# The down projection of a decoder step: weights unsplit and stationary, the result turned at the end

## Chip, cores, metric

One Trainium2 chip, all 8 cores of it. Each core runs the same program on its own 64 rows of the prompt and its own sample row; the cores exchange nothing. The metric is the device time of the slowest core in microseconds.

## What is computed

One inference step of a decoder layer (model width 1024, 512 prompt rows, 8 sample rows): stick-breaking attention beside a state-space group, an output projection, cross-attention into 256 memory tokens, and a gated MLP with a causal convolution of width 3. The change is in the MLP, which comes last, and in the final norm:

```python
def _conv_ffn(h, prev, w_gate, w_up, conv_w, conv_b, w_down):     # D_FF = 2816
    gate_in = h @ w_gate
    buf = jnp.concatenate([prev, gate_in], axis=1)
    conv = conv_b
    for j in range(CONV_W):
        conv = conv + conv_w[j] * buf[:, j:j + t]
    return (jax.nn.gelu(conv) * (h @ w_up)) @ w_down, buf[:, -(CONV_W - 1):]
...
x = x + f                       # in _layer: f is the result above, h = _rmsnorm(x, g_ffn)
y_prompt = _rmsnorm(yp, g_final)
```

All of it is in float32.

## The kernel before

Weights come from HBM in blocks of 128 x 1024 float32 (512 KB), numbered n = 0 to 123 in the order of use. SP loads them in that order: `load_block(n)` waits until the block that last held the slot of n has been used, then issues one DMA. There are 6 slots of the ring `w_raw` and, from the block n = 30 (w_out) on, 15 more (EXTRA) in memory of finished stages (`h_under`, `cmat`, `memx`, `x_under`, `k_after`, `v_after`). The list `extra` says for each which semaphores must be reached before its first load. Since SP issues in order, a load that waits for its slot holds up all later ones. The order from there is w_out, w_mq, w_mo (n = 50 to 57), with eight blocks of the memory values (MV_AT) between them, then from N_FF = 58 the MLP.

A block is used in one of two ways. A DIRECT block is a float32 stationary operand as it was loaded: `direct(n, ...)` waits for the block once (`wait_raw`), then runs over 8 slices of 128 columns, with 68 moving columns (this core's rows). It loads each slice whole (128x128) where n is odd and below N_FF, or in two strips of 64 (`tiled`, L750). In the trace each float32 product is two weight loads (PEld) and two matmuls (PE): 32 matmuls for a block in strips, 16 for a whole one. A SPLIT block is cut into a rounded part (`high`, ScalarE, L1115) and the rest (`low`), and three fp32r products make up for one; `w_pair` keeps three pairs, two in `w_hi`/`w_lo` (which lie over `w_under`) and one in `w_third` (over `mt_u2`).

The MLP runs over 22 tiles of 128 features. FF_ORDER is gate t, up t, down t-2 for each t, then the last two downs. Gate and up are DIRECT, in strips, with the weights stationary. On VectorE `read_tile` scales both results, `first_taps` does two taps of the convolution and `multiply` the product with the other branch; ScalarE does the third tap and GELU. The down blocks are SPLIT. ScalarE rounds them (`high`), VectorE makes the rest (`low_of_down`, L1832), `multiply` also splits the activation (L1823, L1825), and `down` (L968) holds the activation stationary (128x65) and streams the weights as two halves of 512 columns, three products each (`wide_three`, L616 to L618). The result, 65 rows of 1024, builds up in two PSUM banks over all 22 tiles. `residual_rows` (L961) starts the sum with x itself, by eight float32 products with the identity (L965).

At the end ScalarE squares the two halves straight from PSUM as each is done (L1357, L1360), takes the inverse root, and VectorE scales the rows (L1847), which SP stores.

Of the kernel before, what the change touches and what calls it, by code (L numbers as in the profile page):

```python
# [15 lines left out]
F32 = mybir.dt.float32  # L16
# [7 lines left out]
P = 128  # L24
# [46 lines left out]
for _t in range(FT + LAG):  # L71
# [3 lines left out]
        FF_ORDER.append(("down", _t - LAG))  # L75
N_END = N_FF + len(FF_ORDER)
FF_AT = {key: N_FF + i for i, key in enumerate(FF_ORDER)}
SPLIT = tuple(range(N_U, N_Q)) + tuple(range(N_MK, N_GLU)) + MV_AT + \
    tuple(FF_AT["down", t] for t in range(FT))
DIRECT = tuple(n for n in range(N_END) if n not in SPLIT)  # L80
RING = 6
EARLY, LATE = 7, 8
EXTRA = EARLY + LATE
N_WIDE = N_OUT

_widths = dict(g_mix=8, lam_re=PAIRS, lam_im=PAIRS, log_dt=PAIRS, g_mem_q=8, g_mem_kv=8, g_ffn=8,
               g_sb=4, g_ssm=4, b_glu=4, conv_w0=FT, conv_w1=FT, conv_w2=FT, conv_b=FT, sb_bias=HEADS,
# [29 lines left out]
def build(nc, xT, memT, wblk, cols_d, bc_d, dskip_d, consts_d, pages_d, kpool, vpool, kmem, vmem,  # L117
# [4 lines left out]
    def sem(name):  # L122
        return ctx.enter_context(nc.semaphore(name))

    def sbuf(name, shape, dt=F32):
        return ctx.enter_context(nc.sbuf_tensor(name, shape, dt))
# [4 lines left out]
    with ctx:  # L131
# [95 lines left out]

        a_ff = cube(u2flat, 640 + (KT + 2) * S, 3, OUTS)
        sq_mix = cube(u2flat, 640 + (KT + 2) * S + 3 * OUTS, AT, S)
        a_hi = sbuf("a_hi", [P, 3, OUTS], F32R)  # L230
        a_lo = sbuf("a_lo", [P, 3, OUTS], F32R)

        end_rows = qre[0:OUTS, :, :, :].rearrange("p k i g -> p (k i g)")
        g_rows, y_rows = end_rows[:, 0:D], end_rows[:, D:2 * D]
# [41 lines left out]
        hi_done = sem("hi_done")  # L276
        dve_lo = sem("dve_lo")
        pool_lo = sem("pool_lo")
        ff_lo = sem("ff_lo")
        split_done = sem("split_done")  # L280
        direct_done = sem("direct_done")
        h_hi_done = sem("h_hi_done")
# [88 lines left out]
        conv_done = sem("conv_done")  # L371
        ff_gelu = sem("ff_gelu")
        a_made = sem("a_made")
        a_rounded = sem("a_rounded")
        a_split = sem("a_split")
        g_loaded = sem("g_loaded")
        y_half = sem("y_half")
        y_root = sem("y_root")
        y_scaled = sem("y_scaled")

# [27 lines left out]
        def place(c):  # L408

            return slice(NW * (c % 4), NW * (c % 4 + 1))  # L410
# [9 lines left out]
        extra += [(k_after[:, i, :], [(o_read, 4), (k_stored, 16)]) for i in range(2)]  # L420
        extra += [(v_after[:, i, :], [(o_read, 4), (v_stored, 16)]) for i in range(2)]

        def slot_of(n):
            i = (n - N_WIDE) % (RING + EXTRA)
            if n < N_WIDE:
                return n % RING
            return RING + i if i < EARLY else i - EARLY if i < EARLY + RING else i

        def raw(n):
            i = slot_of(n)  # L430
            return w_raw[:, i, :] if i < RING else extra[i - RING][0]
# [4 lines left out]
        def wait_raw(eng, n):  # L436
            eng.wait_ge(raw_loaded[slot_of(n)], 16 * loads_of(n))

        def w_pair(n):

            s = SPLIT.index(n)
            i = s % 2 if n < N_MK else (s - SPLIT.index(N_MK)) % 3
            return (w_hi[:, i, :], w_lo[:, i, :]) if i < 2 else (w_third[:, 0, :], w_third[:, 1, :])

        def wait_low(eng, n, half=2):

            s = SPLIT.index(n)
            if n < N_K:
                eng.wait_ge(dve_lo, 2 * s + half if s < 2 else s + 3)
            elif n >= N_FF:  # L450
                eng.wait_ge(ff_lo, s - SPLIT.index(FF_AT["down", 0]) + 1)
            else:
                eng.wait_ge(pool_lo, s - N_K + 1)

# [98 lines left out]
        def _(pool):  # L553
# [45 lines left out]
            for tail in (om_flat[:, KT * S:], probT_flat[:, 2 * MH * S:]):  # L599
                ins = nc.gpsimd.memset(tail, 0.0)  # L600
            ins.then_inc(tails_zeroed, 1)
            for n in SPLIT[SPLIT.index(N_MK) + 2:SPLIT.index(FF_AT["down", 0])]:
                low(n)


# [1 line left out]
        def _(pe):  # L607
# [7 lines left out]
            def wide_three(out, stationary, moving, first, last):  # L615
                pe.matmul(out, stationary[0], moving[0], start=first, stop=False, skip_group_check=True)  # L616
                pe.matmul(out, stationary[0], moving[1], start=False, stop=False, skip_group_check=True)  # L617
                return pe.matmul(out, stationary[1], moving[0], start=False, stop=last, skip_group_check=True)  # L618
# [339 lines left out]
                                        skip_group_check=True)  # L958
                ins.then_inc(om_done, 1)

            def residual_rows():  # L961

                pe.wait_ge(x_added, 4)
                for kt in range(KT):
                    pe.matmul(pj[0:OUTS, kt // 4, P * (kt % 4):P * (kt % 4 + 1)], x_own[:, kt, HALO:HALO + OUTS], ident,  # L965
                              start=(kt % 4 == 0), stop=False, skip_group_check=True)

            def down(n, t):  # L968
                wait_low(pe, n)
                pe.wait_ge(a_split, t + 1)  # L970
                for b in range(2):
                    half = slice(512 * b, 512 * (b + 1))
                    ins = wide_three(pj[0:OUTS, b, :], (a_hi[:, t % 3, :], a_lo[:, t % 3, :]),
                                     tuple(w[:, half] for w in w_pair(n)), False, t == FT - 1)
                    if b == 0 and t == FT - 1:
                        ins.then_inc(y_half, 1)
                ins.then_inc(split_done, 1)

            pe.wait_ge(acc_zeroed, 1)
# [100 lines left out]
            for kind, t in FF_ORDER:  # L1082
                n = FF_AT[kind, t]
                if kind == "gate":
                    if t >= 4:
                        pe.wait_ge(gate_done, t - 3)
                    direct(n, aux[:, t % 4, 0:NW], h_flat, 3 if t == 0 else 0)
                    if t == 0:
                        pe.wait_ge(own_reduced, 2)
                        column_sums(aux[:, 3, :], own_sums, own_summed)  # L1090
                elif kind == "up":
                    if t >= 2:
                        pe.wait_ge(up_read, t - 1)
                    direct(n, pj[:, 2 + t % 2, 0:NW], h_flat)
                else:
                    if t == 0:
                        residual_rows()
                    down(n, t)


        @block.scalar
        def _(act):
            order = Order(act, act_order)

            def high(s):
                n = SPLIT[s]
                wait_raw(act, n)
                third = SPLIT.index(N_MK) + 2
                if s == third:

                    act.wait_ge(y_done, 1)
                elif s >= 2:

                    act.wait_ge(split_done, s - 1 if s < third else s - 2)
                nc.scalar.activation(w_pair(n)[0], raw(n), ACT.Copy).then_inc(hi_done, 1)  # L1115
# [228 lines left out]
                                     ACT.Gelu_apprx_tanh).then_inc(ff_gelu, 1)  # L1344

            for t in range(FT):
                if t >= 1:
                    high(SPLIT.index(FF_AT["down", t - 1]))
                last_tap(t)
                if t >= 1:  # L1350
                    open_gate(t - 1)
            high(SPLIT.index(FF_AT["down", FT - 1]))
            open_gate(FT - 1)
            nc.scalar.preload_act_table_set("natural_log_exp_and_others")

            act.wait_ge(y_half, 1)
            order.done(nc.scalar.activation(y_square, pj[0:OUTS, 0, :], ACT.Square, accum_out=y_stat[:, 0:1]))  # L1357
            order.done(nc.scalar.activation(y_stat[:, 1:2], y_stat[:, 0:1], ACT.Copy, scale=1.0 / D, bias=EPS))
            act.wait_ge(split_done, len(SPLIT))
            order.done(nc.scalar.activation(y_square, pj[0:OUTS, 1, :], ACT.Square, accum_out=y_stat[:, 2:3]))  # L1360
            order.done(nc.scalar.activation(y_stat[:, 3:4], y_stat[:, 2:3], ACT.Ln, scale=1.0 / D,
                                            bias=y_stat[:, 1:2]))
            nc.scalar.activation(y_stat[:, 3:4], y_stat[:, 3:4], ACT.Exp, scale=-0.5).then_inc(y_root, 1)
# [3 lines left out]
        def _(dve):  # L1367
# [447 lines left out]
            def multiply(t):  # L1815

                dve.wait_ge(ff_gelu, t + 1)
                tt(a_ff[:, t % 3, :], up[:, t % 2, outs], conv[:, t % 2, outs], ALU.mult).then_inc(a_made, 1)
                dve.wait_ge(a_made, t + 1)
                if t >= 3:  # L1820

                    dve.wait_ge(split_done, SPLIT.index(FF_AT["down", t - 3]) + 1)
                nc.vector.tensor_copy(a_hi[:, t % 3, :], a_ff[:, t % 3, :]).then_inc(a_rounded, 1)  # L1823
                dve.wait_ge(a_rounded, t + 1)
                tt(a_lo[:, t % 3, :], a_ff[:, t % 3, :], a_hi[:, t % 3, :].bitcast(F32), ALU.subtract).then_inc(  # L1825
                    a_split, 1)

            def low_of_down(t):
                n = FF_AT["down", t]
                dve.wait_ge(hi_done, SPLIT.index(n) + 2)  # L1830
                hi, lo = w_pair(n)
                tt(lo, raw(n), hi.bitcast(F32), ALU.subtract).then_inc(ff_lo, 1)  # L1832

            for t in range(FT):
                read_tile(t)
                if t >= 1:
                    low_of_down(t - 1)
                    multiply(t - 1)
                first_taps(t)
            low_of_down(FT - 1)  # L1840
            multiply(FT - 1)

            dve.wait_ge(y_root, 1)
            dve.wait_ge(g_loaded, 16)
            for b in range(2):
                half = slice(512 * b, 512 * (b + 1))
                stt(out=y_rows[:, half], in0=pj[0:OUTS, b, :], scalar=y_stat[:, 3:4], in1=g_rows[:, half], op0=ALU.mult,  # L1847
                    op1=ALU.mult).then_inc(y_scaled, 1)


# [116 lines left out]
```

## Time and profile before

| | us |
|---|---|
| median of 3 runs | 367.9 |
| lowest and highest run | 366.92, 393.57 |
| the profiled execution | 369.07 |
| its span on the slowest core (core 2) | 367.0 |
| spans of all cores | 360.2 to 367.0 |
| PE busy on core 2 | 326.8 |

The rows further down come from the profiled execution, on core 2 where no other is named. Times count from the start of that core's span. PE is the matmuls, PEld the weight loads that run beside them, DVE is VectorE, ACT ScalarE, SPq the queue that issues the loads. In a timeline a row merges instructions in sequence: start, length from the first start to the last end, line, output and input, shapes, count. The end of a matmul in the trace lies after the start of the next, so the time that a group takes is read from its start to the start of the next group. In the chain of waits a row is a piece of the chain that ended last: start, length, what ran ("issue": the engine waited for nothing that the profile shows).

### The profile page before, as it was taken

How to read it: one execution, taken by the hardware profiler on the slowest of the kernel's cores; microseconds unless marked ns; L12 is line 12 of the kernel's file. 1: busy time of each engine (PE TensorE's matmuls, PEld its weight loads, DVE VectorE, ACT ScalarE, POOL GpSimd, SP SyncE). 2: the span in 40 equal slices, each digit the busy share in tenths (PEclk: the TensorE clock that was granted, in tenths of full speed). 3: DMA queues.
4: the chain of work that ended last, by engine and by line, in shares of the span. 5: the costliest groups of instructions: out<-in, count | busy, mean ns of one | idle time of the engine just before them, and what ended most of it. 6: DMA issues, size and time to landing. Idle time of an engine off the chain costs nothing.

```text
span 367.0 us, 9824 instructions; the slowest of 8 cores (360.2 to 367.0 us)
## 1 busy us (share of the span) xinstructions
PE 326.8 (89%) x4262; PEld 291.5 (79%) x4262; DVE 210.7 (57%) x534; ACT 149.5 (41%) x293; POOL 68.0 (19%) x49
## 2 busy tenths in 40 slices
PE   6699987899779775999999999999978999998892
PEld 4689987799769775998999999789967777776661
DVE  2889599499999954342361220130072776775573
ACT  4878635511551164656441112121051535343333
POOL 3000522212154014563350224000000000000000
PEclk9699998999969955999999999999996999999998
DMA  7991138301113294967982999970899899999801
GB/s 166 313 320 60 29 88 246 138 20 57 58 25 91 102 303 135 255 219 215 316 295 75 308 321 333 331 293 6 267 292 329 271 315 326 339 334 313 304 6 31
DMA packets 25031, 75.68 MB, mean 206 GB/s; under 512 B 5096, under 2 KB 7288, under 8 KB 24604
## 3 DMA queue, kind: packets, MB, share of 16 engines
q1 hardware_dynamic: 24668, 74.00, 63.4%
q0 software_dynamic: 320, 1.05, 1.1%
q8 instruction: 34, 0.56, 0.6%
q14 instruction: 9, 0.07, 0.1%
HBM read 73.13 MB, written 0.87 MB: 202 GB/s over the span
## 4 chain that ended last, share of the span: by engine, by line
PE 69%; DVE 21%; issue 5%; DMA 2%; ACT 2%; SPq 0%; DVEq 0%
PE aux L753 13%; PE pj L753 11%; PE pj L616 5%; PE pj L610 5%; PE pj L611 5%; PE pj L612 5%; PE pj L617 5%; PE pj L618 5%; DMA w_raw<-in 2%; DVE states L1574 2%; PE aux L935 2%; PE pj L803 2%; DVE states L1575 1%; DVE states L1567 1%; DVE turns L1532 1%
## 5 line engine op out<-in xcount | busy, mean ns | idle before, releaser
L560 POOL TENSOR_TENSOR w_lo<-w_raw,w_hi 128x1024 fp32r<-128x1024 f32 x17 | 41.6, 2447 | 106.8 <-ACT w_hi L1115 106.8
L610 PE MATMUL pj<-h_hi,w_hi 128*128 128x260 f32 x128 | 38.7, 302 | 8.6 <-DVE w_lo L1423 4.7
L1115 ACT ACTIVATE w_hi<-w_raw 128x1024 fp32r<-128x1024 f32 x25 | 26.4, 1054 | 33.2 <-PE pj L618 17.0
L611 PE MATMUL pj<-h_lo,w_hi 128*128 128x260 f32 x128 | 37.6, 294 | 0.0
L612 PE MATMUL pj<-h_hi,w_lo 128*128 128x260 f32 x128 | 37.6, 294 | 0.0
L610 PEld LDWEIGHTS pj<-h_hi,w_hi 128*128 128x128 f32 x128 | 25.8, 202 | 10.5 <-issue 5.3
L611 PEld LDWEIGHTS pj<-h_lo,w_hi 128*128 128x128 f32 x128 | 25.7, 201 | 0.0
L612 PEld LDWEIGHTS pj<-h_hi,w_lo 128*128 128x128 f32 x128 | 25.7, 200 | 0.0
L1335 ACT ACTIVATE mt_u<-mt_u 128x3 f32<-128x3 f32 x22 | 4.5, 206 | 49.5 <-DVE mt_u L1801 49.5
L753 PE MATMUL pj<-h_own,w_raw 128*64 128x68 f32 (+1 forms) x320 | 17.1, 242 | 5.3 <-issue 5.3
L753 PEld LDWEIGHTS pj<-h_own,w_raw 128*64 128x64 f32 (+1 forms) x320 | 15.6, 153 | 6.1 <-issue 5.7
L616 PE MATMUL pj<-w_hi,h_hi 128*128 128x256 f32 x64 | 18.0, 281 | 0.0
L618 PE MATMUL pj<-w_hi,h_lo 128*128 128x256 f32 x64 | 18.0, 281 | 0.0
L617 PE MATMUL pj<-w_lo,h_hi 128*128 128x256 f32 x64 | 18.0, 281 | 0.0
L1803 DVE TENSOR_TENSOR acc<-pj,rinv_own 128x68 f32<-128x68 f32 x22 | 5.0, 229 | 21.3 <-PE pj L753 21.3
L753 PEld LDWEIGHTS aux<-h_own,w_raw 128*64 128x64 f32 (+1 forms) x336 | 15.0, 145 | 2.6 <-issue 1.7
L753 PE MATMUL aux<-h_own,w_raw 128*64 128x68 f32 (+1 forms) x336 | 16.4, 233 | 0.5 <-DVE h_own L1742 0.5
L610 PE MATMUL pj<-m_hi,w_hi 128*128 128x256 f32 x48 | 14.8, 307 | 0.0
L616 PE MATMUL pj<-w_hi,a_hi 128*65 128x512 f32 x30 | 12.9, 429 | 1.4 <-DVE a_lo L1825 1.4
L611 PE MATMUL pj<-m_lo,w_hi 128*128 128x256 f32 x48 | 14.0, 291 | 0.0
L612 PE MATMUL pj<-m_hi,w_lo 128*128 128x256 f32 x48 | 14.0, 291 | 0.0
L1667 DVE TENSOR_TENSOR states<-pj,rinv_m 128x256 f32<-128x256 f32 x8 | 3.4, 424 | 18.1 <-PE pj L612 11.1
(380 smaller groups left out, 930.3 us busy)
## 6 DMA issues: line engine op xcount, KB each, us to landing
w_raw<-in SPq DMA_DIRECT2D x57, 512.0 KB, 11.0
h_under<-in SPq DMA_DIRECT2D x20, 512.0 KB, 10.8
x_under<-in SPq DMA_DIRECT2D x16, 512.0 KB, 10.8
memx<-in SPq DMA_DIRECT2D x10, 512.0 KB, 12.5
k_after<-in SPq DMA_DIRECT2D x8, 512.0 KB, 12.6
v_after<-in SPq DMA_DIRECT2D x8, 512.0 KB, 12.7
cmat<-in SPq DMA_DIRECT2D x6, 512.0 KB, 11.9
x<-in SPq DMA_DIRECT2D x4, 520.0 KB, 10.0
```

What stands on the lines that cost most here:

```text
L560: nc.gpsimd.tensor_tensor(lo, raw(n), hi.bitcast(F32), ALU.subtract).then_inc(pool_lo, 1)
L610: pe.matmul(out, s_hi, m_hi_, start=first, stop=False)
L611: pe.matmul(out, s_hi, m_lo_, start=False, stop=False)
L612: ins = pe.matmul(out, s_lo, m_hi_, start=False, stop=last)
L616: pe.matmul(out, stationary[0], moving[0], start=first, stop=False, skip_group_check=True)
L617: pe.matmul(out, stationary[0], moving[1], start=False, stop=False, skip_group_check=True)
L618: return pe.matmul(out, stationary[1], moving[0], start=False, stop=last, skip_group_check=True)
L753: ins = pe.matmul(out[r:r + strip, 0:S], stationary[:, r:r + strip], moving[:, 0:S], start=first, stop=last, skip_group_check=True)
L803: ins = pe.matmul(bank[group(q), at_:at_ + OC + 1], stationary, moving, start=(a == 0 and i == 0 and term == 0), stop=(a == AT - 1 and i = ...
L935: ins = pe.matmul(bank, qm[:, o, f, :], keys[:, f, :], start=(o + dd == 0), stop=(o + dd == 2), skip_group_check=True)
L1115: nc.scalar.activation(w_pair(n)[0], raw(n), ACT.Copy).then_inc(hi_done, 1)
L1574: nc.vector.tensor_tensor_scan(sr[:, c], r4, sr[:, c], 0.0, ALU.mult, ALU.add)
```

## The change

The down blocks become DIRECT. `down` holds the weight block stationary, as eight whole 128x128 slices, and streams the unsplit activation (65 columns). The result is then feature-major, 128 features by 65 rows in eight places of two PSUM banks. The splits of weights and activation, the semaphores for them and `residual_rows` leave. At the end VectorE adds each half of the result to x (`x_own`, feature-major as well), PE turns it by four transposes per half into the banks `aux`, and squares and scaling read those. The split buffers are not needed once the last memory values are done: w_under (4 blocks) and the part of mt_u2 under the third pair (2) become six weight slots (LAST), first filled by n = 70 to 75. The slots before are used as before up to n = 69; then the six, then all 27 in turn.

```diff
-SPLIT = tuple(range(N_U, N_Q)) + tuple(range(N_MK, N_GLU)) + MV_AT + \
-    tuple(FF_AT["down", t] for t in range(FT))
+SPLIT = tuple(range(N_U, N_Q)) + tuple(range(N_MK, N_GLU)) + MV_AT
-EARLY, LATE = 7, 8
-EXTRA = EARLY + LATE
+EARLY, LATE, LAST = 7, 8, 6
+EXTRA = EARLY + LATE + LAST
+FIRST_RING = list(range(RING, RING + EARLY)) + list(range(RING)) + list(range(RING + EARLY, RING + EARLY + LATE))
+TURN = 19
+RING_OF_ALL = FIRST_RING[TURN:] + FIRST_RING[:TURN] + list(range(RING + EARLY + LATE, RING + EXTRA))
+SLOTS = [n % RING for n in range(N_WIDE)] + FIRST_RING + FIRST_RING[:TURN] + \
+    list(range(RING + EARLY + LATE, RING + EXTRA))
+while len(SLOTS) < N_END:
+    SLOTS += RING_OF_ALL
...
+        split_used = len(SPLIT)
+        extra += [(w_under[:, i, :], [(split_done, split_used - 2)]) for i in (1, 3)]
+        extra += [(mt_u2[:, 1024 * i:1024 * (i + 1)], [(split_done, split_used - 1)]) for i in range(2)]
+        extra += [(w_under[:, i, :], [(split_done, split_used)]) for i in (0, 2)]
...
-            def residual_rows():
-
-                pe.wait_ge(x_added, 4)
-                for kt in range(KT):
-                    pe.matmul(pj[0:OUTS, kt // 4, P * (kt % 4):P * (kt % 4 + 1)], x_own[:, kt, HALO:HALO + OUTS], ident,
-                              start=(kt % 4 == 0), stop=False, skip_group_check=True)
-
             def down(n, t):
-                wait_low(pe, n)
-                pe.wait_ge(a_split, t + 1)
-                for b in range(2):
-                    half = slice(512 * b, 512 * (b + 1))
-                    ins = wide_three(pj[0:OUTS, b, :], (a_hi[:, t % 3, :], a_lo[:, t % 3, :]),
-                                     tuple(w[:, half] for w in w_pair(n)), False, t == FT - 1)
-                    if b == 0 and t == FT - 1:
+
+                wait_raw(pe, n)
+                if t == 0:
+                    pe.wait_ge(x_added, 4)
+                pe.wait_ge(a_made, t + 1)
+                for c in range(KT):
+                    ins = pe.matmul(pj[:, c // 4, place(c)][:, 0:OUTS], raw(n)[:, P * c:P * (c + 1)], a_ff[:, t % 3, :],
+                                    start=(t == 0 and c % 4 == 0), stop=(t == FT - 1), skip_group_check=True)
+                    if c == 3 and t == FT - 1:
                         ins.then_inc(y_half, 1)
-                ins.then_inc(split_done, 1)
+                ins.then_inc(direct_done, 1)
+
+            def turn_result(b):
+                pe.wait_ge(y_added, b + 1)
+                for kt in range(4):
+                    ins = pe.transpose(aux[0:OUTS, b, P * kt:P * (kt + 1)], x_own[:, 4 * b + kt, HALO:HALO + OUTS], ident)
+                ins.then_inc(y_turned, 1)
...
+            for b in range(2):
+                turn_result(b)
...
             for t in range(FT):
-                if t >= 1:
-                    high(SPLIT.index(FF_AT["down", t - 1]))
                 last_tap(t)
...
-            act.wait_ge(y_half, 1)
-            order.done(nc.scalar.activation(y_square, pj[0:OUTS, 0, :], ACT.Square, accum_out=y_stat[:, 0:1]))
+            act.wait_ge(y_turned, 1)
+            order.done(nc.scalar.activation(y_square, aux[0:OUTS, 0, :], ACT.Square, accum_out=y_stat[:, 0:1]))
...
             def multiply(t):
 
                 dve.wait_ge(ff_gelu, t + 1)
+                if t >= 3:
+
+                    dve.wait_ge(direct_done, DIRECT.index(FF_AT["down", t - 3]) + 1)
                 tt(a_ff[:, t % 3, :], up[:, t % 2, outs], conv[:, t % 2, outs], ALU.mult).then_inc(a_made, 1)
-                dve.wait_ge(a_made, t + 1)
...
-                nc.vector.tensor_copy(a_hi[:, t % 3, :], a_ff[:, t % 3, :]).then_inc(a_rounded, 1)
-                dve.wait_ge(a_rounded, t + 1)
-                tt(a_lo[:, t % 3, :], a_ff[:, t % 3, :], a_hi[:, t % 3, :].bitcast(F32), ALU.subtract).then_inc(
-                    a_split, 1)
-
-            def low_of_down(t):
...
+            for b in range(2):
+                if b == 0:
+                    dve.wait_ge(y_half, 1)
+                else:
+                    dve.wait_ge(direct_done, len(DIRECT))
+                result = x_own[:, 4 * b:4 * b + 4, HALO:HALO + OUTS]
+                tt(result, own(pj[:, b, :], OUTS), result, ALU.add).then_inc(y_added, 1)
```

## Rows read from the trace of the kernel before

**Rows 1.** Span and granted clock of the slowest core.

```profile
core 2: 367.0 us, clock 0.941
```

**Rows 2.** The page, parts 1 and 3: PE's busy time; the instruction queue's packets.

```profile
PE 326.8 (89%) x4262; PEld 291.5 (79%) x4262; DVE 210.7 (57%) x534; ACT 149.5 (41%) x293; POOL 68.0 (19%) x49
...
q8 instruction: 34, 0.56, 0.6%
```

**Rows 3.** Waits from 262 us to the end: total, times, longest, in us.

```profile
PE pj L753 <- issue: 7.0, 4, 3.3
...
PE pj L616 <- DVE a_lo L1825: 1.4, 2, 0.8
```

**Rows 4.** The chain of waits from 230 us on, core 2.

```profile
247.43 0.45 PE aux L952 x4
...
272.95 0.53 PE pj L753 x17
273.48 3.33 issue
...
277.98 3.61 PE pj L965 x16
...
333.24 1.65 issue
...
341.91 1.69 issue
```

**Rows 5.** Windows: busy time of each engine, PE clock, DMA share, GB/s.

```profile
245.00:257.00 12.00, 10.67 (x116) 10.15 (x115) 0.53 (x1) 1.80 (x8) 0.00 (x0) 1.00 0.08 16
...
276.80:283.40 6.60, 6.59 (x39) 5.46 (x39) 2.48 (x8) 0.18 (x1) 0.00 (x0) 0.57 1.02 347
283.40:347.00 63.60, 59.56 (x1155) 45.15 (x1156) 43.12 (x144) 26.17 (x64) 0.00 (x0) 1.00 0.97 319
347.00:361.40 14.40, 12.94 (x196) 8.56 (x190) 9.95 (x32) 7.13 (x16) 0.00 (x0) 1.00 0.05 14
```

**Rows 6.** Timeline of SP: two loads merged, the second of them held up.

```profile
230.92 24.85 SPq L482 DMA_DIRECT2D v_after<-in  x2
```

**Rows 7.** Timeline of PE, one tile: gate, up, down, next gate.

```profile
290.48 1.17 PE L753 MATMUL aux<-h_own,v_after 128*64 128x68 f32 x32
...
291.48 1.12 PE L753 MATMUL pj<-h_own,h_under 128*64 128x68 f32 x32
...
292.53 0.45 PE L616 MATMUL pj<-w_hi,a_hi 128*65 128x512 f32 x1
...
294.06 1.17 PE L753 MATMUL aux<-h_own,cmat 128*64 128x68 f32 x32
```

**Rows 8.** The chain of waits of core 0.

```profile
275.50 1.89 PE pj L965 x16
```

**Rows 9.** Timeline of PE in w_mo: whole (x16), then strips and whole merged (x48).

```profile
258.36 2.00 PE L753 MATMUL pj<-turns,cmat 128*128 128x68 f32 x16
260.29 3.10 PE L753 MATMUL pj<-turns,h_under 128*64 128x68 f32 x48
263.32 3.10 PE L753 MATMUL pj<-turns,memx 128*64 128x68 f32 x48
```

**Rows 10.** Timeline of the end.

```profile
360.70 0.59 ACT L1357 ACTIVATE qre<-pj 65x512 f32<-65x512 f32 x1 [1.24 <-PE pj L618]
...
360.96 0.40 PE L618 MATMUL pj<-w_hi,a_lo 128*65 128x512 f32 x1
...
361.65 0.59 ACT L1360 ACTIVATE qre<-pj 65x512 f32<-65x512 f32 x1
...
362.93 1.41 DVE L1847 SCALAR_TENSOR_TENSOR qre<-pj,y_stat,qre 65x512 f32<-65x512 f32 x2 [3.30 <-ACT y_stat L1363]
```

**Rows 11.** An add of a half to x (by line), and transposes (timeline).

```profile
L1748 DVE TENSOR_TENSOR x_own<-pj,x_own x2: 442/442/442, 260.4 to 266.5; 128x272 f32<-128x272 f32 x2
64.55 1.69 PE L674 MATMUL aux<-consts,states 128*128 128x128 f32 x14
```

More of the change, by code:

```diff
@@ L229, in build @@
         sq_mix = cube(u2flat, 640 + (KT + 2) * S + 3 * OUTS, AT, S)
-        a_hi = sbuf("a_hi", [P, 3, OUTS], F32R)
-        a_lo = sbuf("a_lo", [P, 3, OUTS], F32R)
         end_rows = qre[0:OUTS, :, :, :].rearrange("p k i g -> p (k i g)")
@@ L278, in build @@
         pool_lo = sem("pool_lo")
-        ff_lo = sem("ff_lo")
         split_done = sem("split_done")
@@ L373, in build @@
         a_made = sem("a_made")
-        a_rounded = sem("a_rounded")
-        a_split = sem("a_split")
         g_loaded = sem("g_loaded")
         y_half = sem("y_half")
+        y_added = sem("y_added")
+        y_turned = sem("y_turned")
         y_root = sem("y_root")
@@ L421, in build @@
         extra += [(v_after[:, i, :], [(o_read, 4), (v_stored, 16)]) for i in range(2)]
+        split_used = len(SPLIT)
+        extra += [(w_under[:, i, :], [(split_done, split_used - 2)]) for i in (1, 3)]
+        extra += [(mt_u2[:, 1024 * i:1024 * (i + 1)], [(split_done, split_used - 1)]) for i in range(2)]
+        extra += [(w_under[:, i, :], [(split_done, split_used)]) for i in (0, 2)]
         def slot_of(n):
[L424 to L427, printed above, removed]
+            return SLOTS[n]
         def raw(n):
@@ L449, in wait_low @@
                 eng.wait_ge(dve_lo, 2 * s + half if s < 2 else s + 3)
-            elif n >= N_FF:
-                eng.wait_ge(ff_lo, s - SPLIT.index(FF_AT["down", 0]) + 1)
             else:
@@ L601, in _ @@
             ins.then_inc(tails_zeroed, 1)
-            for n in SPLIT[SPLIT.index(N_MK) + 2:SPLIT.index(FF_AT["down", 0])]:
+            for n in SPLIT[SPLIT.index(N_MK) + 2:]:
                 low(n)
@@ L1095, in _ @@
                 else:
-                    if t == 0:
-                        residual_rows()
                     down(n, t)
+            for b in range(2):
+                turn_result(b)
         @block.scalar
@@ L1351, in _ @@
                     open_gate(t - 1)
-            high(SPLIT.index(FF_AT["down", FT - 1]))
             open_gate(FT - 1)
             nc.scalar.preload_act_table_set("natural_log_exp_and_others")
-            act.wait_ge(y_half, 1)
-            order.done(nc.scalar.activation(y_square, pj[0:OUTS, 0, :], ACT.Square, accum_out=y_stat[:, 0:1]))
+            act.wait_ge(y_turned, 1)
+            order.done(nc.scalar.activation(y_square, aux[0:OUTS, 0, :], ACT.Square, accum_out=y_stat[:, 0:1]))
             order.done(nc.scalar.activation(y_stat[:, 1:2], y_stat[:, 0:1], ACT.Copy, scale=1.0 / D, bias=EPS))
-            act.wait_ge(split_done, len(SPLIT))
-            order.done(nc.scalar.activation(y_square, pj[0:OUTS, 1, :], ACT.Square, accum_out=y_stat[:, 2:3]))
+            act.wait_ge(y_turned, 2)
+            order.done(nc.scalar.activation(y_square, aux[0:OUTS, 1, :], ACT.Square, accum_out=y_stat[:, 2:3]))
             order.done(nc.scalar.activation(y_stat[:, 3:4], y_stat[:, 2:3], ACT.Ln, scale=1.0 / D,
@@ L1817, in multiply @@
                 dve.wait_ge(ff_gelu, t + 1)
+                if t >= 3:
+                    dve.wait_ge(direct_done, DIRECT.index(FF_AT["down", t - 3]) + 1)
                 tt(a_ff[:, t % 3, :], up[:, t % 2, outs], conv[:, t % 2, outs], ALU.mult).then_inc(a_made, 1)
-                dve.wait_ge(a_made, t + 1)
-                if t >= 3:
-                    dve.wait_ge(split_done, SPLIT.index(FF_AT["down", t - 3]) + 1)
-                nc.vector.tensor_copy(a_hi[:, t % 3, :], a_ff[:, t % 3, :]).then_inc(a_rounded, 1)
-                dve.wait_ge(a_rounded, t + 1)
-                tt(a_lo[:, t % 3, :], a_ff[:, t % 3, :], a_hi[:, t % 3, :].bitcast(F32), ALU.subtract).then_inc(
-                    a_split, 1)
-            def low_of_down(t):
[L1829 to L1832, printed above, removed]
             for t in range(FT):
@@ L1836, in _ @@
                 if t >= 1:
-                    low_of_down(t - 1)
                     multiply(t - 1)
                 first_taps(t)
-            low_of_down(FT - 1)
             multiply(FT - 1)
+            for b in range(2):
[5 more added lines that the diff above has]
+                tt(result, own(pj[:, b, :], OUTS), result, ALU.add).then_inc(y_added, 1)
             dve.wait_ge(y_root, 1)
@@ L1846, in _ @@
                 half = slice(512 * b, 512 * (b + 1))
-                stt(out=y_rows[:, half], in0=pj[0:OUTS, b, :], scalar=y_stat[:, 3:4], in1=g_rows[:, half], op0=ALU.mult,
+                stt(out=y_rows[:, half], in0=aux[0:OUTS, b, :], scalar=y_stat[:, 3:4], in1=g_rows[:, half], op0=ALU.mult,
                     op1=ALU.mult).then_inc(y_scaled, 1)
```

## Prediction

> **What bounds the kernel now.** I read the spans of the cores first: core 2 is the slowest, 367.0 us [rows 1], where the fastest takes 360.2. The profiled execution took 369.07 us, so 2.1 us lie around the span; the median of the runs shown, 367.9 us, is 1.2 us lower. The sum below is a difference within this execution, and I add it to the median. The page's first part has PE busy for 89% of the span [rows 2], so the question is what PE does in the stage that the change touches, from the first gate block to the end.
>
> The waits of that stage come next. PE never waits there for a weight to land. It waits for DVE's split of the activation, 1.4 us in two waits, and it loses 7.0 us, in up blocks, to "issue", time in which it waits for nothing that the profile shows [rows 3]. The chain of waits places these: the first, 3.33 us, splits a single up block after 17 of its 32 matmuls [rows 4]. A weight block is waited for before its first matmul, not in the middle, so that is no weight. The page has a queue for instructions with 34 packets [rows 2]; 2 x 4262 PE instructions over 34 packets are 251 each, and the losses lie about one packet's worth of instructions apart or a multiple of it. I read them as PE's own code arriving late behind the weights: they stop when the weights do.
>
> The windows say the same of the DMA: it is full from 283 to 347 us (share 0.97), nearly silent afterwards (0.05) while PE runs on to 361.4, and idle from 245 to 257 us (0.08) [rows 5]. There SP sits before a load for the slot of the first w_mo block [rows 6]. So weights are ahead of PE, and **the stage is paced by PE**, tile by tile. One tile is gate 1.00 us (290.48 to 291.48), up 1.05 (to 292.53) and down 1.53 (to 294.06): 3.58 us [rows 7]. The clock matters once: after the first stall core 2 ran at half clock (0.57 over 276.8 to 283.4 us [rows 5]), and the eight residual products of L965 took 3.61 us [rows 4] where core 0, without the dip, took 1.89 [rows 8].
>
> **The down block itself.** Before: two halves of three matmuls with 512 moving columns, 1.53 us. After: eight products with a whole 128x128 F32 stationary and 65 moving columns, each of them two loads and two matmuls, 16 pairs. The trace has this form: odd w_mo blocks are 16 pairs of 128x128 with 68 columns. One takes 1.93 us from its start to the next block's (258.36 to 260.29), and a whole block with a strip block takes 3.03 (260.29 to 263.32), so the strip block ahead of a whole one costs 1.10, switch included [rows 9]. Do 65 columns make it shorter than 68? L952 has the same stationary with 96 columns and needs 0.45 us for four [rows 4], 0.11 each, no more than the 0.12 of 1.93/16. So columns don't set it, the load does. I take 1.93. The lower bound is 16 x 0.11 = 1.8; the upper is the same with the 0.10 to 0.15 us of switch beside it counted again, 2.05. The gain of 0.40 us per block has the wrong sign: 22 x (1.93 - 1.53) = **+8.8 us** (bounds +5.9 and +11.4). Strips of 64, as gate and up use, do a whole block's work in 1.00 to 1.05 us [rows 7]; the change doesn't use them.
> The Trainium skill (TensorE: Matmul & The Clock Gate, LDWEIGHTS) makes the load cost columns/1.2 ns, whatever streams after it, which speaks against this change. That is 107 ns for 128, 1.71 us for 16, and with it alone the term would be 22 x 0.18 = +4.0; the rows of w_mo, gaps included, decide.
>
> **L965 goes.** Eight residual products, 3.61 us here, 1.89 at full clock. The half-clock stretch was caused by the stall ahead of it, and that stall stays (no PE instruction before it changes). It then falls on the first down block, which doubles. So I take **-1.9 us**; bounds -3.6 and -1.7.
>
> **The split goes.** ACT's rounding (L1115) and DVE's L1832, L1823 and L1825 leave, 22 times each. Both engines have room (PE is the one busy in every window), so this is worth only the two waits at the end, where down 20 and 21 wait for DVE: **-1.4 us** [rows 3]. Afterwards multiply(21) still has down 19 and down 20, 3.9 us, as cover; its chain (read of up, two taps, GELU, product) is shorter than that, so no new wait. The wait in multiply moves to direct_done of the down three tiles earlier, which is long past.
>
> **The end.** Before, the last matmul ends at 360.96 + 0.40 = 361.36 and the scaling starts at 362.93, 1.57 us later [rows 10]. After, PE has turn_result(0) behind down 21 in order; DVE's add of half 0 (0.44, as L1748 [rows 11]) has been done under down 21. Four transposes at 0.12 (L674: 14 in 1.69 us [rows 11]) with 0.28 of latency: ACT's first Square can start 0.5 us after the last matmul. From the first Square to the second is 0.95 (360.70 to 361.65), from there to the scaling 1.28 [rows 10]. The add and transposes of half 1 hide under the first Square. 0.5 + 0.95 + 1.28 = 2.75 against 1.57: **+1.2 us** (bounds 0.8, with the first Square fully overlapped, and 2, if each step waits for the last).
>
> **Six more slots.** Blocks 70 to 75 go there, released by the last three memory_values, so SP no longer stands for 24.85 us [rows 6] and the silent window is filled. A block is 0.524 MB / 319 GB/s = 1.64 us [rows 5]; six are 9.9 us, so weights end near 337 instead of 347. As PE waits for no weight this is worth nothing by itself. If that cover were gone, the most it could be worth is the same 9.9 us. mv_out and the load of g_rows, behind these loads on SP, go out earlier; nobody waits for them until the end.
>
> **Code.** The stalls are the open term. Per tile PE gets 64 + 64 + 32 = 160 instructions where it had 64 + 64 + 12 = 140 (load and matmul counted apart). A packet of 251 lasts 251/140 x 3.58 = 6.4 us before, 251/160 x 3.98 = 6.2 after: not much less. But a packet that holds only one down block is shorter (one down plus some 220 strip instructions at 0.016 us: 5.4 us; with two downs 6.9), and there will be more of those: 1.57 downs per packet on average, down from 1.79, so some 43% of the packets against 21%. The late stalls of 1.65 and 1.69 us [rows 4] are of that size. With the DMA full to 337 us, 8 packets: 3.5 x 1.6 = 5.6; before, after the first stall, 7.0 - 3.3 = 3.7. I take the difference, **+1.9 us**; bounds -3.7 (all late ones gone, as the DMA is full for less time) and +5 (each of some ten packets half a microsecond later still).
> The Trainium skill (Runtime: NRT & Kernel Launch, Instruction fetch mechanics) has code fetched in blocks of 256 instructions while the block before runs, its cost mostly hidden. The packet size agrees with the 251; that it is hidden doesn't, by the 7.0 us of "issue".
>
> **Sum.** 8.8 - 1.9 - 1.4 + 1.2 + 1.9 = +8.6 us; 367.9 + 8.6 = **376.5 us**. A change of 2% (7.4 us: 360.5 or 375.3) is about what a measurement of this kernel can tell from none.
>
> **Rivals.** (A, the forecast) PE paces, whole blocks cost 1.93, stalls a little longer: 373.5 to 379.5; its middle lies just beyond 2%.
> (B) The stalls shrink. Weights end 10 us sooner and the silent window takes traffic from the stage; for it speaks that no loss of PE is seen once the DMA is silent, against it that the stage still begins with a full DMA and the fast strip blocks. Without the late ones 367.9 + 8.8 - 1.9 - 1.4 + 1.2 - 3.7 = 370.9; without any (-7.0), 367.6. No change by 2%.
> (C) The stalls grow with the extra instructions, or the dip of the clock reaches more of them and lands on load-paced blocks: +5 instead of +1.9, and another 1.9: 380 to 382.
> (D) Other side, faster: whole blocks are paced by their 65 columns and not by their loads. Then a block does what a strip block does, 1.05 us: 22 x (1.05 - 1.53) = -10.6, and 367.9 - 10.6 - 1.9 - 1.4 + 1.2 = 355. It decides from 1.63 us per block downwards (1.53 + 2.1/22), and is past 2% from 1.3. The w_mo rows speak against it, as does the 96-column row.
>
> **Chances.** A 0.52, B 0.24, C 0.17, D 0.07. A lies about two thirds beyond 375.3; so faster by over 2% 0.07, within 2% 0.41, slower by over 2% 0.52. The range 369 to 382 leaves out D, the end of B (no stall at all) and what lies past C. A's own is 373.5 to 379.5.
>
> **What would show it.** Right: a tile's period of 3.98 us between stalls, down starts 1.93 before the next gate; no PE wait for a weight; DMA share near 1 through 245 to 257 us and silent from about 337; no L965; 2.7 to 2.8 us from the last matmul to the scaling. Wrong: a down block under 1.6 us; PE waiting for w_raw or for a_made; or an "issue" total in the stage far from 9 us, which is the term I trust least.

## The result and the profile after

| us | before | after |
|---|---|---|
| median of 10 runs each | 367.89 | 376.4 |
| median without those at a lower clock (8 and 7 runs) | 367.5 | 374.95 |
| ratio of these, 95% interval | | 1.020, 1.0154 to 1.0245 |
| the profiled execution, span of its slowest core | 369.07, 367.0 (core 2) | 374.85, 372.8 (core 0) |

In some executions of any of these kernels the cores of one die run at a lower granted clock and the time is some per cent longer, so every time from here on is a median of the others.

The change makes the kernel slower by 2.0%, 7.4 us. That it is slower is clear, but the interval (5.7 to 9.0 us) lies around the 2% that I took as the bound of what a measurement can tell. The forecast was +8.6 us, 376.5.

The page after, the rows that answer to [rows 2]:

```profile
PE 331.7 (89%) x4474; PEld 312.1 (84%) x4474; DVE 178.3 (48%) x470; ACT 128.7 (35%) x271; POOL 68.0 (18%) x49
...
q8 instruction: 35, 0.57, 0.7%
```

DVE and ACT lose 32 and 21 us of work, and it buys no more than the two waits for the split: PE, which paces the stage, has 212 matmuls more. The instruction queue has one packet more.

PE's timeline after, one tile (gate, up, down, next gate), against [rows 7]:

```profile
278.85 1.17 PE L756 MATMUL aux<-h_own,x_under 128*64 128x68 f32 x32
279.85 1.12 PE L756 MATMUL pj<-h_own,x_under 128*64 128x68 f32 x32
280.89 2.00 PE L971 MATMUL pj<-mt_u,x_under 128*128 128x65 f32 x16
282.82 1.17 PE L756 MATMUL aux<-h_own,k_after 128*64 128x68 f32 x32
```

Gate 1.00, up 1.04, down 1.93: 3.97 us where it was 3.58. The down block makes the difference.

PE's waits from 262 us to the end, against [rows 3]:

```profile
PE pj L756 <- issue: 6.6, 3, 2.8
...
PE aux L756 <- issue: 1.4, 3, 0.6
...
PE pj L971 <- issue: 1.0, 1, 1.0
```

The wait for DVE's split is gone and no weight is waited for. "Issue" is 9.0 us on this core. The chain of waits has the four longest of these losses:

```profile
273.52 2.78 issue
...
302.80 0.96 issue
...
310.05 1.59 issue
...
324.85 2.28 issue
```

They end at 276.30, 303.76, 311.64 and 327.13 us. The trace also records each packet of the instruction queue: packets landed at 274.79, 302.32, 310.46 and 325.75 us, 1.2 to 1.5 us before these ends. On all eight cores together the weight loads have 39 gaps of over 0.25 us between 270 and 350 us. Every one ends 0.9 to 1.6 us after such a landing, and on each core they lie 125 or 126 weight loads apart, or a multiple of that. So this "issue" is PE's own code arriving late, which the prediction had argued from positions alone.

SP's timeline and the windows, against [rows 6] and [rows 5] (in the windows PE clock, DMA share and GB/s are the last three columns):

```profile
232.37 0.91 SPq L485 DMA_DIRECT2D w_under<-in  x2
242.01 1.03 SPq L485 DMA_DIRECT2D mt_u<-in  x2
244.87 1.02 SPq L485 DMA_DIRECT2D w_under<-in  x2
245.93 9.88 SPq L485 DMA_DIRECT2D v_after<-in  x2
```

```profile
245.00:257.00 12.00, 10.67 (x117) 10.15 (x115) 0.56 (x1) 1.84 (x8) 0.00 (x0) 1.00 0.94 306
...
283.00:337.00 54.00, 47.70 (x948) 45.34 (x946) 13.20 (x70) 8.22 (x36) 0.00 (x0) 1.00 0.97 318
337.00:347.00 10.00, 10.00 (x193) 9.65 (x192) 2.90 (x16) 1.37 (x6) 0.00 (x0) 1.00 0.01 2
```

The six slots do what they should: the silence of 245 to 257 us is filled (0.94), and the weights end at 337 us, ten earlier. PE then still has 29 us of work left.

The end, against [rows 10]:

```profile
362.27 3.74 PE L971 MATMUL pj<-mt_u,k_after 128*128 128x65 f32 x32
...
366.48 0.59 ACT L1357 ACTIVATE qre<-aux 65x512 f32<-65x512 f32 x1 [3.39 <-PE aux L980]
...
367.43 0.59 ACT L1360 ACTIVATE qre<-aux 65x512 f32<-65x512 f32 x1
...
368.71 1.41 DVE L1842 SCALAR_TENSOR_TENSOR qre<-aux,y_stat,qre 65x512 f32<-65x512 f32 x2 [2.24 <-ACT y_stat L1363]
```

The last matmul ends at 362.27 + 3.74 = 366.01; 0.47 us to the first Square, 0.95 to the second, 1.28 to the scaling: 2.70 us where it was 1.57.

### The profile page after: what moved, and what is told of

Read it like the earlier page. It is cut to its first block, busy times and chain, and to the rows that moved or that the text cites. A ratio compares the mean times of both kernels' runs of the same rounds, so it can differ in the third digit from the quotient of the medians.

```text
span 372.8 us, 10140 instructions; the slowest of 8 cores (367.1 to 372.8 us)
## 1 busy us (share of the span) xinstructions
PE 331.7 (89%) x4474; PEld 312.1 (84%) x4474; DVE 178.3 (48%) x470; ACT 128.7 (35%) x271; POOL 68.0 (18%) x49
## 4 chain that ended last, share of the span: by engine, by line
PE 70%; DVE 20%; issue 5%; DMA 2%; ACT 2%; SPq 0%; DVEq 0%
PE aux L756 13%; PE pj L971 11%; PE pj L756 11%; PE pj L613 5%; PE pj L615 5%; PE pj L614 5%; DMA w_raw<-in 2%; PE pj L619 2%; DVE states L1574 2%; PE pj L621 2%; PE pj L620 2%; PE aux L938 2%; PE pj L806 1%; DVE states L1575 1%; DVE states L1567 1%
## 5 line engine op out<-in xcount | busy, mean ns | idle before, releaser
L1118 ACT ACTIVATE w_hi<-w_raw 128x1024 fp32r<-128x1024 f32 x20 | 21.1, 1056 | 33.5 <-PE pj L621 17.3
L1801 DVE TENSOR_TENSOR mt_u<-aux,mt_u 128x68 f32<-128x68 f32 x22 | 5.0, 228 | 42.4 <-PE aux L756 42.4
L756 PE MATMUL pj<-h_own,w_raw 128*64 128x68 f32 (+1 forms) x320 | 16.2, 237 | 4.4 <-issue 4.4
L715 PE MATMUL aux<-mt_u,x_under 128*128 128x128 f32 x64 | 9.7, 315 | 4.3 <-DVE scratch L1564 4.3
## 6 DMA issues: line engine op xcount, KB each, us to landing
v_after<-in SPq DMA_DIRECT2D x6, 512.0 KB, 10.5
```

Source lines behind the costliest of these rows:

```text
L715: ins = pe.matmul(aux[:, part, P * r:P * (r + 1)], w2[:, k, :], u2[:, k, 0:NCH], start=True, stop=True)
L756: ins = pe.matmul(out[r:r + strip, 0:S], stationary[:, r:r + strip], moving[:, 0:S], start=first, stop=last, skip_group_check=True)
```

## The experiments

All edits are to the changed kernel unless said otherwise; times are medians. They ask four things: is a whole block paced by its loads; are the "issue" losses PE's own code held up by the weights' traffic; what are the slots worth; and what is left of the difference when the losses are taken away.

**Fewer moving columns** (one execution).

```diff
-  ins = pe.matmul(pj[:, c // 4, place(c)][:, 0:OUTS], raw(n)[:, P * c:P * (c + 1)], a_ff[:, t % 3, :], ...
+  ins = pe.matmul(pj[:, c // 4, place(c)][:, 0:32], raw(n)[:, P * c:P * (c + 1)], a_ff[:, t % 3, 0:32], ...
```

> The changed kernel with 32 instead of 65 moving columns in every down product; the other 33 rows of the MLP's result are left out. Theory (a whole stationary block is paced by its 16 loads): the down block stays at 1.93 us and the tile at 3.98. Rival (its columns pace it): 16 x 33 columns fewer, about 0.2 to 0.4 us less per block, 5 to 9 us less in all.

PE's timeline, a down block and the gate behind it:

```profile
284.54 1.97 PE L971 MATMUL pj<-mt_u,w_under 128*128 128x32 f32 x16
286.44 1.17 PE L756 MATMUL aux<-h_own,w_under 128*64 128x68 f32 x32
```

1.90 us with half the columns, against 1.93: the loads pace it. The whole was not faster, 379.75 us. On the slowest core the granted clock stood at half (0.5) from 326.8 to 340.5 us, beginning 1.7 us behind a loss (timeline of PE, then a window):

```profile
325.07 0.69 PE L756 MATMUL pj<-h_own,k_after 128*64 128x68 f32 x15 [1.21 <-issue]
```

```profile
326.00:340.00 14.00, 14.00 (x162) 13.61 (x161) 2.53 (x15) 1.37 (x6) 0.00 (x0) 0.53 0.71 247
```

From 265 to 350 us the mean core of this execution stood at half clock for 11.1 us, against 4.7 in the changed kernel. These 6.4 us more are some 3.2 us of work (my estimate: half of them), of the 4.6 us by which the mean of the cores' spans is longer (374.6 against 370.0). So most of it is the clock and not the block; why the clock fell for longer is not shown.

**Strips in the down block.**

```diff
-  ins = pe.matmul(pj[:, c // 4, place(c)][:, 0:OUTS], raw(n)[:, P * c:P * (c + 1)], a_ff[:, t % 3, :], ...
+  for r in range(0, P, STRIP):
+      ins = pe.matmul(pj[r:r + STRIP, c // 4, place(c)][:, 0:OUTS],
+                      raw(n)[:, P * c + r:P * c + r + STRIP], a_ff[:, t % 3, :], ...
```

> The changed kernel with every down block loaded in strips of 64, as gate and up are. Theory (PE paces the stage, and its own code arrives late while the weights fill the DMA): a down block falls from 1.93 to about 1.05 us, so the tile's own work from 3.98 to 3.1 us and the stage by 19 us; but PE now gets 192 instructions per tile, a packet of 251 lasts only 4.1 us, and with a packet coming every 6.5 to 7 us while the DMA is full the stalls grow from about 8 to about 25 us. Together 376 - 19 + 15 = about 372 us (367 to 376), the tile without stalls 3.1 us after the weights have ended. Rival (the stalls have nothing to do with code, so they stay as they are): 376 - 19 = 357 us.

369.6 us, of two executions. PE's waits and the window of the full DMA:

```profile
PE pj L972 <- issue: 7.6, 3, 3.4
PE pj L756 <- issue: 7.4, 4, 3.0
PE aux L756 <- issue: 5.4, 3, 2.3
```

```profile
283.00:337.00 54.00, 38.69 (x1052) 37.56 (x1051) 12.68 (x66) 7.53 (x33) 0.00 (x0) 0.88 0.95 314
```

The stage should have lost 19 us of PE work, and the kernel got 5 us faster: the "issue" losses rose to 20.4 us with the 192 instructions per tile, and the clock was granted at 0.88 on this core. All 77 gaps in the weight loads of the eight cores end 0.9 to 1.6 us after a packet's landing, and they lie 126 or 127 loads apart, or a multiple of that. From 268 to 333 us packets came 6.5 us apart (mean of the cores), where a packet of strips is 4.1 us of work.

**A quarter of the traffic**, once in each kernel. The blocks from n = 77 (changed kernel) or 71 (kernel before) on are loaded in their first 256 columns only; the other products run with what the slot held before.

```diff
-  eng.dma_start(raw(n), wblk[n]).then_inc(raw_loaded[slot_of(n)], 16)
+  if n >= 77:                                             # 71 in the kernel before
+      eng.dma_start(raw(n)[:, 0:256], wblk[n][:, 0:256]).then_inc(raw_loaded[slot_of(n)], 16)
+  else:
+      eng.dma_start(raw(n), wblk[n]).then_inc(raw_loaded[slot_of(n)], 16)
```

> The changed kernel, but every weight block from n = 77 on is loaded by a quarter only (columns 0 to 255), so the MLP computes with old weights in the rest; PE's instructions are the same. Theory (late code is caused by the weights' traffic): with the DMA a quarter full the stalls of the stage, about 8 us, fall below 1.5 us, the first one included, the half-clock stretches go with them, and the time is 376 - 8 = 368 us; the tile stays at 3.98 us. Rival (the losses called issue are PE's own, or the waits for weights under another name at a block's start): under the first no change, 376 us, under the second the same 368 but with the losses at the first matmul of a block.

> The kernel before, with every weight block from n = 71 on loaded by a quarter only, so the MLP computes with old weights in the rest. It takes the stalls out of the kernel before as the same edit did for the changed kernel (364.5 us). Theory: stalls of 4.5 to 7 us per core and the first half-clock stretch go, 367.5 - 7 = 360 to 361 us; the changed kernel without stalls then stands 3 to 5 us above it, and the terms without stalls, 22 x 0.40 - 1.4 - 1.9 + 1.2 = +6.7 us, are too large by what is missing. Rival (the whole-block term is as predicted to the end): 364.5 - 6.7 = 358 us.

364.4 us for the changed kernel, 357.75 for the one before. In both, on all cores, PE has no "issue" wait of 0.2 us or more left in the stage, the one of the first up blocks included, and no stretch at half clock; of the waits of the kernel before, this one stays:

```profile
PE pj L619 <- DVE a_lo L1828: 1.4, 2, 0.8
```

PE's instructions are the same as ever, so the losses are made by the weights' traffic; with the half-clock stretches that follow them they cost 9.7 us of the kernel before (367.4 to 357.75) and 10.5 of the changed one (374.95 to 364.4). What is left, 364.4 - 357.75 = 6.7 us, is the change without them: the prediction's other terms sum to 6.7. My own guess in the second of these expectations, that they were too large, fell.

**Without the six slots.** The list `SLOTS` goes round in 21 again, and the six entries of `extra` leave.

```diff
-EXTRA = EARLY + LATE + LAST
+EXTRA = EARLY + LATE
...
-SLOTS = [n % RING for n in range(N_WIDE)] + FIRST_RING + FIRST_RING[:TURN] + \
-    list(range(RING + EARLY + LATE, RING + EXTRA))
+SLOTS = [n % RING for n in range(N_WIDE)]
 while len(SLOTS) < N_END:
-    SLOTS += RING_OF_ALL
+    SLOTS += FIRST_RING
```

> The changed kernel without the six additional slots: 21 slots as before the change, blocks 70 and 71 waiting as they did. Theory (weights are ahead of PE anyway, the slots only move traffic): no PE wait for a weight; SP stands for 25 us again, the DMA is idle from 245 to 257 us and full until 347 instead of 336; the late stalls get 1 to 2 us longer: 377 us (375 to 379). Rival (the slots are worth the silence that they fill): 376 + 10 = 386 us.

378.05 us, ratio to before 1.0297 (1.0259 to 1.0335). SP stands again (230.63 us, for 24 us), and no weight is waited for. The slots are worth some 3 us, of the 10 us by which the weights end earlier. As no weight is waited for with them or without, that must come through late code and the clock behind it: the mean core stood at half clock for 8.1 us from 265 to 350 us without them, for 4.7 with them.

**Three loads in flight.**

```diff
+  if n >= 70:
+      wait_raw(eng, n - 3)
   eng.dma_start(raw(n), wblk[n]).then_inc(raw_loaded[slot_of(n)], 16)
```

> The changed kernel with at most three weight loads in flight from n = 70 on: SP waits for block n - 3 to have landed before it issues block n. Theory, first form (a packet of code waits behind the depth of what is queued): the stalls of the stage fall from 8 to under 4 us, and the time to 371 us (368 to 373). Second form (it waits for its share of full engines, whatever the depth): stalls and time as they are, 376 us. Rival (three loads don't fill the DMA): weights come late, PE waits for a weight at a block's start and the time rises over 380 us.

365.6 us, ratio to before 0.9955 (0.993 to 0.998): some 9 us less than the changed kernel, for one wait on a queue that computes nothing. On core 0, the slowest, one loss is left, with the half clock behind it:

```profile
274.79 0.69 PE L758 MATMUL pj<-h_own,w_raw 128*64 128x68 f32 x15 [1.99 <-issue]
275.41 3.25 PE L973 MATMUL pj<-mt_u,x_under 128*128 128x65 f32 x16
278.59 2.08 PE L758 MATMUL aux<-h_own,x_under 128*64 128x68 f32 x32
```

```profile
283.00:337.00 54.00, 54.00 (x1082) 52.12 (x1083) 15.38 (x81) 8.90 (x39) 0.00 (x0) 1.00 0.88 274
```

The same bytes move, at 274 instead of 318 GB/s, the DMA is still busy for 88%, and PE is busy for 54.00 of 54.00 us. Packets of code now come 6.1 us apart (mean of the cores, 268 to 333 us), as in the light run, where no code is late; without the limit it was 7.1. So it is not the number of bytes moved that holds up the code. Whether it is the depth of what is queued, or that the DMA is not quite full, this run does not separate. The rows also show the first down block at half clock: 3.18 us instead of 1.93.

**The same limit in two other kernels**: with strips (three and four in flight), and in the kernel before.

> Down blocks in strips and at most three loads in flight, the two edits that were run apart. Theory (code waits behind what is queued; without that wait the tile is 3.1 us of PE): PE now overtakes the weights. With three in flight a block took 0.524 MB / 274 GB/s = 1.91 us, 47 blocks from 256 us on end near 346, and down 21 and the end take 8 us more: 354 us (350 to 359), PE waiting for weights at the start of blocks. Rival (strips and their extra instructions cost what they cost with full queues, some 20 us of stalls): 365 us or more.

> As the strips with three loads in flight, but with four. Theory: the DMA is fuller (about 300 GB/s, 1.75 us a block: weights end near 339 to 341), while a packet of code waits longer, about 5 us against a packet's 4.1 us of work, so about 1 us of stall per packet returns until the weights end: 350 to 358 us, near the run with three. Rival (the depth doesn't matter below the six or so that the queue held): 350 us and no stalls.

> The kernel before, with at most three loads in flight from n = 70 on and nothing else. Theory: its stalls, 4.5 to 7 us per core, fall to under 2, but with 21 slots 53 blocks are left at 256 us, and at 1.91 us each they end near 357: PE, which could be done near 355, waits for the last weights, and the time is 362 to 366 us, within 2% of before. Rival (the stalls of the kernel before have another cause than the queue's depth): no change of them, 367 us or, with late weights, over 370.

All three missed. Strips took 368.2 us (ratio 0.999, 0.9964 to 1.0017) with three and 373.2 (1.0148, 1.01 to 1.0196) with four in flight. With three, PE's waits and windows on the slowest core:

```profile
PE pj L974 <- issue: 7.4, 4, 2.4
PE pj L758 <- issue: 3.7, 4, 2.0
PE aux L758 <- issue: 3.2, 3, 2.4
```

```profile
283.00:337.00 54.00, 43.94 (x1215) 42.60 (x1217) 14.06 (x73) 8.22 (x37) 0.00 (x0) 0.84 0.89 282
337.00:352.00 15.00, 12.93 (x331) 12.65 (x328) 3.78 (x21) 2.74 (x12) 0.00 (x0) 0.74 0.65 221
```

14.3 us of loss remain, 0.3 to 2.4 us at a time, and 13.1 to 22.4 us on the other cores. Packets came 5.65 us apart (mean of the cores), so with 4.1 us of work in a packet PE still waits for its code. Whole blocks make a packet last 5.4 to 6.9 us (the prediction's estimate), which fits that three in flight were enough there and are not here. The clock does not tell slow cores from fast ones: cores 4 and 5, with over 54 us at half clock between 265 and 350 us, took 364.0 and 358.8 us, and cores 2 and 3, with under 7, took 361.2 and 364.4.

With four in flight the DMA was full again, and packets came 6.5 us apart, as in the strips without a limit (the window of the slowest core):

```profile
283.00:337.00 54.00, 42.66 (x1034) 41.45 (x1034) 12.38 (x65) 7.54 (x33) 0.00 (x0) 0.74 1.00 317
```

That speaks for the tenth of the DMA's time that three in flight leave free, rather than for the depth by itself; no run sets the two apart.

The kernel before, with three in flight, took 377.72 us (1.0262, 1.0194 to 1.0329). Its chain of waits from 285 us on, core 2:

```profile
286.86 5.30 DMA x_under<-in
292.23 5.84 DMA v_after<-in
298.13 5.29 DMA h_under<-in
303.49 5.61 DMA h_under<-in
```

Each row is one load, issued when the load three before it had landed. With three in flight a tile's three weights take that long, 5.3 to 5.8 us, where PE needs 3.58. The weights pace it to 354 us, so its losses to code are gone after the first (1.8 us on this core, then 0.1 and less from 285 us on) and a worse one stands in their place. It has 53 blocks left at 257 us and a PE of 3.58 us per tile; the changed kernel has 47 and 3.97. Which of the two, the head start of the six slots or the slower PE, makes the limit free there was not tried apart.

**A version that beats both.** Three loads in flight, up block 1 whole, and the last three down blocks in strips, when the weights have ended.

```diff
-  strip = P if n < N_FF and n % 2 else STRIP
+  strip = P if n < N_FF and n % 2 or n == FF_AT["up", 1] else STRIP
...
+  strip = STRIP if t >= FT - 3 else P                 # in down, with the loop over strips
```

> The changed kernel with at most three loads in flight (365.9 us so far), and two small edits to the same end: up block 1 whole instead of in strips (32 instructions fewer in the packet that runs out first: its work rises from 3.8 to some 4.7 us), and the last three down blocks in strips, after the weights have ended. Theory: the first stall, 0.1 to 2.0 us with its half-clock stretch on the slowest core, goes for 0.9 us of PE; the three downs save 3 x 0.88 = 2.6 us: 361 to 364 us, faster than both kernels. Rival (the end is set by GELU and the product of tile 21, or the clock falls in the strips): no gain at the end, 366 us.

362.45 us, ratio to before 0.9861 (0.9812 to 0.991): faster than both, by 1.4% against the kernel before, a difference that the interval tells from none but that is under the 2%. PE's timeline on the slowest core, the whole up block and the last three downs:

```profile
272.29 2.00 PE L758 MATMUL pj<-h_own,w_raw 128*128 128x68 f32 x16
274.22 1.17 PE L758 MATMUL aux<-h_own,w_raw 128*64 128x68 f32 x32
...
351.66 1.10 PE L975 MATMUL pj<-mt_u,x_under 128*64 128x65 f32 x32
352.59 2.09 PE L975 MATMUL pj<-mt_u,k_after 128*64 128x65 f32 x64
```

No "issue" wait is left on that core, and three downs take 3.0 us instead of 5.6. The two edits were run together, some 3 us on top of the limit; what each gives alone was not tried.

## Why the prediction was right or wrong

**What bounds the kernel.** PE, by its tiles: shown. With a quarter of the traffic and no losses to code, the two kernels stand 6.7 us apart, which is what PE's own terms sum to.

**The down block, +8.8.** 1.93 us in the profile, as read from the odd w_mo blocks; that loads pace it was shown by the 32 columns.

**L965, -1.9.** It left, and where the clock falls behind the first loss, it falls on the first down block, as forecast (3.18 us in the run with three loads in flight). On the slowest core of the profile after, core 0, it did not fall: that down block took 1.93 us (276.92 to 278.85).

**The split, -1.4, and the end, +1.2.** Up 21 to the end of the last matmul went from 6.2 to 5.6 us (360.43 to 366.01), and the end from 1.57 to 2.70: +1.1. These four terms together are 6.7, and the light pair gives 6.7.

**The slots, 0 by themselves.** Some 3 us, through the code; not the 9.9 that they could have been worth at most.

**Code, +1.9.** This is the term that was mis-sized. The change is 7.4 us and the other terms 6.7, so 0.7 us are left for it, with an interval of the change that is wider than the term itself. The means over the cores of each profile say the same: 362.6 and 370.0 us, and 354.1 and 360.8 in the light pair, so 7.4 against 6.7. On the slowest core the losses went from 7.3 us (the 7.0 of the up blocks, and 0.3 in a gate block that the prediction left out) to 9.0. But summed from the chain of every core they are 4.5 to 7.4 us before, mean 5.9, and 4.4 to 9.1 after, mean 6.1. The late ones, for which the prediction has 3.7 and 5.6, are 3.2 and 3.6 on the mean core. What grew more is the time at half clock from 265 to 350 us, 2.6 us on the mean core before and 4.7 after. So the step that fails is the one from the slowest core, which is slow because of its losses, to the kernel: late losses of the size seen there, 1.6 us, were counted for every packet that holds only one down block, and on the mean core the late losses hardly grew. Each profile is one execution, so how the 0.7 us divide stays open. That the forecast of 376.5 stands so near the 376.4 of all ten runs is luck. The identification behind the term, code held up by queued weights, was argued from positions and is now shown; that a wait on SP gives most of it back, I had not seen.

**Rivals.** B (the losses shrink) and C (they grow) were the two sides of that term, and neither came: it is 0.7 us. The chances for within 2% and beyond it, 0.41 and 0.52, are not decided by an interval that spans the bound. D, a block paced by its columns, is refuted by 1.93 us with 65 columns and 1.90 with 32.

## What to carry to other kernels

Before a matmul is turned round, compare what each form pays per block: here 128 columns of float32 stationary cost as much with 32 moving columns as with 68, and the split form that it replaced streamed 512 columns per load. Work taken from engines that don't set the pace bought only the 1.4 us for which PE had waited for them, and the deeper prefetch some 3 us here, through the code, as nobody waited for data. Look for losses in the middle of a run of matmuls, at equal counts of instructions, and compare them with the landings of the instruction queue's packets: if they are code held up by the weights' traffic, a limit on loads in flight can give them back, as long as the weights don't become late by it.

## What the runs showed that I had not expected

A wait on SP alone, with the same bytes moved, took some 9 us off, and the DMA at 88% instead of 97% lost nothing. The granted clock followed the losses further than I had thought: from 265 to 350 us the mean core stood at half clock for 2.6 us in the kernel before, 4.7 in the changed one, 14.5 with strips and 36.7 with strips and three in flight, against 0.9 in the changed kernel with three in flight and none in the two light runs.
